# Output-gate slots moved into the head stage, four merge-gate blocks moved behind it

## The chip, the cores and the metric

The kernel runs on the 8 cores of one Trainium2 chip. Cores 0 to 3 own 128 prompt frames each, core 4 the sample, and cores 5 to 7 repeat core 4's work, so that all eight run the same program. The time is that of the slowest core, in microseconds (us), on the device. Engines are named TensorE (PE; PEld is its weight load), VectorE (DVE), ScalarE (ACT), GpSimd (POOL) and SyncE (SP).

## The reference

One layer, D = 2048, all in float32:

```
mod = silu(c) @ ada_w + ada_b -> (shift, scale, gate)       c: one row per sequence
h   = RMSNorm(x) * (1 + scale) + shift
z   = h @ w_in  -> conv input q|k|v, gate A, beta, decay, B: q, k, v, gate B, merge gates mA, mB
o_A = gated delta rule over 64-frame blocks, 8 heads;  o_B = band attention, 8 heads
merged = sigmoid(mA) * (o_A @ w_proj_a) + sigmoid(mB) * (o_B @ w_proj_b)
y = x + gate * (merged @ w_out)
```

The third part of `mod`, called the output gate here, is one row of 2048 numbers: silu(c) times the last 2048 columns of `ada_w`. It isn't needed before the last line. The merge gates are 8 blocks of 512 columns of z (`own` blocks 2 to 9), needed by the two projections.

## The kernel before, in words

Every weight is streamed once, in 576 *slots* of 128 x 512 numbers (256 KB). The list `SLOTS`, made by `weight_slots`, is the order in which TensorE uses them, and every engine walks this list. A slot of kind `unit` or `kv` has up to four *places* (a place is a quarter of it, three matmuls of 512 columns), any other slot one; a `unit` of q has one. The kinds:

- `unit` (96): the conv input of a head, all 512 frames, 12 slots a head. `own` (14 blocks of 16): columns needed for the core's own 128 frames only: gate A (blocks 0, 1), merge gates (2 to 9), q and gate B (10 to 13). `kv` (4 blocks of 16): keys and values of the attention. `gate` (4 blocks of 16): the output gate. `proj_a`, `proj_b`, `out`: the projections.
- The order before: heads 0 to 7, each 12 `unit` slots mixed with 20 `own` slots (56 places a head, `GRID`); `own` 10 and 11; then the `kv` blocks mixed with `own` 12 and 13, the 64 `gate` slots, two after most `kv` slots, and `proj_a`; then `proj_b` and `out`.

**Landing and splitting.** `load(n)` (L482) on SyncE's queue brings slot n into one of 6 landing buffers (`raw`; 10 in the tail), in the order of the list: slot n takes the buffer of slot n - 6, `LAND_BEFORE`. It waits until that slot has been split or, if it is one that isn't split, until TensorE has used it (semaphore `used`, L486 to L487). A slot is split in two float32r parts, so that three fast matmuls give the float32 product: ScalarE writes the high part (`split_hi`, L508), GpSimd or VectorE the low part (`split_lo`, L515; `low_turns` shares them out, 9 of 12 to GpSimd in the heads, 7 in the key/value stage, 2 in the tail). TensorE waits for the low part. `gate` slots aren't split: `gate_slot` (L1805) multiplies the raw float32 slot with `cz`, whose first of 32 columns is silu(c); slot k writes the strip of 32 partitions k % 4 of bank NAT, and each float32 matmul shows as two records. When a gate block of 16 slots is done, VectorE copies the bank to `mrow` (`gate_row`), a matmul with ones adds the strips and spreads the row over all partitions (`gate_spread`), and VectorE adds the bias (`gate_add`); the next block waits for that.

**What sets the order.** Each engine is an in-order list. At slot n an engine first does the splits of `turn_of(n)` (L504): those that `split_ends` (L144) lets in at slot n, up to 3 slots ahead with 6 split buffers, 2 with 4 and 5 with 8. Then, place by place, `run` does the steps due there. The steps of a head come from the table `STEP`, written by hand: a place counted from the head's start, and since a head has 56 places but its steps reach to 124, two or three heads overlap (place 74 of a head is place 18 of the next). The steps that matter here: `gbc` (GpSimd, place 36, `g_wide`, L1327), which TensorE's `grow` (37, L1516) waits for, behind `nat0` (37); `q_turn` (TensorE, 74); `qT` (ScalarE, 77), which `intra` (TensorE, 78, L1600) waits for; `cin0` and `w` (ScalarE, 22 and 79); `u` (TensorE 81, ScalarE 83, L601), which `sa0` (TensorE, 84, L1616) waits for; `sb1` (TensorE, 91), `k_evac` (ScalarE, 37).

**Banks.** PSUM banks 0 and 1 take the units, 2 and 3 alternate for `own` 0 to 11, bank 4 (NAT) serves the steps of the heads, `own` 12 and 13, the gates and `proj_a`. In the key/value stage a `kv` block fills banks 0 to 3 and is evacuated by ScalarE and VectorE (L678, L1064) before the next begins.

Of the kernel before, what the change touches and what calls it, by code (L numbers as in the profile page):

```python
# [24 lines left out]
P = 128  # L25
# [4 lines left out]
OWN = slice(N - P, N)  # L30
KT = D // P
# [22 lines left out]

def weight_slots():
# [23 lines left out]
    for c in range(4):  # L79
        end = 24 + 8 * c  # L80
        counts[end] -= 1
        counts[end + 1] += 1
# [47 lines left out]
for at, (what, b, *_) in enumerate(SLOTS):  # L130
    if not SPLIT[at]:
        PART.append(None)
        PART_BEFORE.append(-1)
        PLACES.append(4)
        continue
    count = 8 if at > WINDOW_END else 6 if what == "unit" or (what == "own" and b < 12) else 4
# [92 lines left out]
def constants():  # L229
# [7 lines left out]
    out[PAIR] = -1.0 * ((r % CH // 2 == c % CH // 2) & (r % CH > c % CH))  # L237
# [21 lines left out]
gate_row gate_ps gate_sb gb_load mrg_a mrg mT_ps m_hi m_lo x_tail0 x_tail1 y_sb y_out0 y_out1 cs_ps cs_sb cs_out  # L259
# [18 lines left out]
def hybrid_layer(nc, io):  # L278
    ctx = ExitStack()
    with ctx:  # L280
# [26 lines left out]
        cz = sb("cz", [P, KT, 32])  # L307
# [14 lines left out]
        ones = sb("ones", [P, P])  # L322
# [73 lines left out]

        K_AT, V_AT = [end_of("kv", 0), end_of("kv", 2)], [end_of("kv", 1), end_of("kv", 3)]
# [136 lines left out]
        def _(act):  # L534
# [116 lines left out]
            def own_exp(b):  # L651
                def go():
                    z = ps[:, 2 + b % 2 if b < 12 else NAT, :]
# [249 lines left out]
        def _(dve):  # L903
# [134 lines left out]
            def own_part(b):  # L1038
                def go():
                    dve.wait_ge(s["own_free"], b + 1)  # L1040
# [102 lines left out]
            def gate_row(c):  # L1143
# [51 lines left out]
            steps += [(end_of("gate", c), gate_row(c)) for c in range(4)] + [(end_of("gate", c) + 4, gate_add(c)) for c in range(4)]  # L1195
# [47 lines left out]
            dve.memset(ones[:, :], 1.0)  # L1243
# [6 lines left out]
            dve.tensor_copy(cz[:, :, 0], cv[:, :]).then_inc(s["cond"], 1)  # L1250
# [65 lines left out]
        def _(pool):  # L1316
# [53 lines left out]
            def q_square(g):  # L1370
                def go():
# [4 lines left out]
                    pool.wait_ge(s["own_free"], 11 + 2 * g)  # L1376
# [111 lines left out]
        def _(pe):  # L1488
# [497 lines left out]
```

## Time and profile before

| | us |
|---|---|
| median of the 3 runs shown | 1113.78 |
| lowest and highest of them | 1110.22 and 1200.2 |
| profiled execution, time | 1105.75 |
| profiled execution, span of the slowest core (4) | 1104.0 |
| spans of the eight cores | 1088.1 to 1104.0 |
| TensorE busy | 986.5 |
| GpSimd busy | 557.0 |
| VectorE busy | 500.3 |
| ScalarE busy | 458.9 |

The stages of the profiled execution: until about 186 us the modulation (`ada_w`, bound by the transfers of 512 KB tiles), 186 to about 684 the eight heads and the end of the last one, 684 to 950 the key/value stage with the attention, then the projections. In the page's 40 slices of 27.6 us, TensorE's busy tenths, its granted clock (tenths of 2.4 GHz) and the transfers' share read so:

```profile
PE   1686758999999999999999998999998997998876
...
PEclk9998968999999999999999999999999999999999
DMA  9899923554546555545555467666765556578996
```

A 9 is 90% or more. The busy time of TensorE is modelled from pipelined matmuls; where two records overlap, their durations add to more than the time they take together, and rows of the order in time merge records of one line: a row "885.99 1.02 ... x2" is two records that start at 885.99 and end 1.02 us later. "[0.88 <-DVE kB L1156]" behind a row is the idle time of the engine just before it and what ended it.

### The profile page before, as it was taken

The page shows a single profiled execution, that of the slowest core. Times are in us where ns is not written, and L with a number is a line of the kernel's source. Part 1 is how long each engine was busy: PE and PEld are TensorE (multiplying, and loading weights), DVE is VectorE, ACT ScalarE, POOL GpSimd, SP SyncE. Part 2 cuts the span into 40 slices and gives each one's busy share as a digit, 9 for nine tenths or more (in the row PEclk, how much of TensorE's full clock was granted, in tenths as well). Part 3 has the DMA queues.
Part 4 walks back from the last instruction along what each step waited for, and adds up shares of the span by engine and source line. Part 5 has one row for each costly group of instructions (what it writes and reads, how often), then busy time and mean ns, then how long its engine had stood idle before and what let it go on. Part 6 is the DMA issues. An engine that isn't in the chain of part 4 may idle for free.

```text
span 1104.0 us, 16746 instructions; the slowest of 8 cores (1088.1 to 1104.0 us)
## 1 busy us (share of the span) xinstructions
PE 986.5 (89%) x6264; PEld 705.6 (64%) x6264; DVE 500.3 (45%) x891; ACT 458.9 (42%) x999; POOL 557.0 (50%) x529
## 2 busy tenths in 40 slices
PE   1686758999999999999999998999998997998876
PEld 0222135778787878878787876886555654786644
DVE  1012264545546354454546366336411116538966
ACT  1231123636354455445454556353312113446663
POOL 2002254866667585857667588467412126633221
PEclk9998968999999999999999999999999999999999
DMA  9899923554546555545555467666765556578996
GB/s 252 253 322 285 329 74 96 158 142 125 158 125 159 143 135 134 154 124 134 149 134 156 126 186 217 169 189 198 183 213 156 173 169 190 145 212 246 265 304 198
DMA packets 137605, 200.97 MB, mean 182 GB/s; under 512 B 11293, under 2 KB 63766, under 8 KB 136884
## 3 DMA queue, kind: packets, MB, share of 16 engines
q1 hardware_dynamic: 129024, 184.59, 58.6%
q10 hardware_dynamic: 8052, 14.66, 4.4%
q0 software_dynamic: 448, 0.65, 0.5%
q8 instruction: 50, 0.82, 0.3%
q14 instruction: 31, 0.25, 0.1%
HBM read 197.20 MB, written 2.66 MB: 181 GB/s over the span
## 4 chain that ended last, share of the span: by engine, by line
PE 63%; DMA 16%; DVE 8%; POOL 6%; issue 4%; ACT 2%; SPq 1%; ACTq 0%; POOLq 0%; DVEq 0%
PE ps L1816 26%; PE ps L1840 15%; DMA wide_raw<-in_ada_w 9%; POOL wlo L520 3%; PE ps L1801 2%; DMA gA<-in_w_out 2%; DMA raw<-in_w_in 2%; PE ps L1492 2%; PE ps L1811 2%; PE ps L1539 2%; DVE wlo L520 2%; PE ps L1569 2%; PE ps L1835 2%; PE ps L1555 2%; PE ps L1629 1%
## 5 line engine op out<-in xcount | busy, mean ns | idle before, releaser
L520 POOL TENSOR_TENSOR wlo<-raw,whi 128x512 fp32r<-128x512 f32 x213 | 290.4, 1374 | 256.7 <-ACT whi L513 256.3
L1816 PE MATMUL ps<-whi,H 128*128 128x512 f32 x892 | 325.7, 413 | 22.2 <-POOL wlo L520 7.2
L513 ACT ACTIVATE whi<-raw 128x512 fp32r<-128x512 f32 x340 | 207.9, 631 | 215.7 <-DMA raw<-in_w_in 117.1
L1816 PEld LDWEIGHTS ps<-whi,H 128*128 128x128 f32 x892 | 168.7, 189 | 90.7 <-issue 25.7
L520 DVE TENSOR_TENSOR wlo<-raw,whi 128x512 fp32r<-128x512 f32 x127 | 112.0, 887 | 182.7 <-ACT whi L513 182.0
L1816 PE MATMUL ps<-wlo,H 128*128 128x512 f32 x446 | 176.0, 395 | 0.0
L1840 PE MATMUL ps<-H,whi 128*128 128x512 f32 x352 | 119.2, 420 | 0.0
L520 POOL TENSOR_TENSOR Ol<-raw,Oh 128x512 fp32r<-128x512 f32 x69 | 93.3, 1361 | 43.6 <-ACT Oh L513 43.5
L1801 PE MATMUL ps<-wide_raw,cz 128*32 128x512 f32 x256 | 70.7, 719 | 47.0 <-DMA wide_raw<-in_ada_w 45.4
L1816 PEld LDWEIGHTS ps<-wlo,H 128*128 128x128 f32 x446 | 84.8, 190 | 12.4 <-issue 0.7
L1460 POOL TENSOR_TENSOR H<-xT,H 128x512 fp32r<-128x512 f32 x16 | 23.3, 1471 | 122.3 <-ACT H L819 122.3
L1840 PE MATMUL ps<-H,wlo 128*128 128x512 f32 x176 | 70.4, 400 | 0.0
L1840 PEld LDWEIGHTS ps<-H,whi 128*128 128x128 f32 x352 | 62.6, 194 | 11.8
L513 ACT ACTIVATE Oh<-raw 128x512 fp32r<-128x512 f32 x96 | 58.6, 633 | 24.8 <-DMA raw<-in_w_in 15.1
L1801 PEld LDWEIGHTS ps<-wide_raw,cz 128*32 128x32 f32 x256 | 10.6, 117 | 88.5 <-DMA wide_raw<-in_ada_w 77.8
L1816 PE MATMUL ps<-Oh,H 128*128 128x512 f32 x132 | 54.0, 422 | 0.6 <-POOL Ol L520 0.6
L1840 PE MATMUL ps<-H,Oh 128*128 128x512 f32 x160 | 53.6, 416 | 0.0
L1008 DVE TENSOR_TENSOR Vn<-U,ps 64x128 f32<-64x128 f32 x64 | 18.2, 284 | 57.2 <-PE ps L1616 56.9
L1811 PE MATMUL ps<-raw,cz 128*32 128x512 f32 x128 | 36.9, 604 | 3.5 <-DVE kB L1156 3.5
L1016 DVE SCALAR_TENSOR_TENSOR St<-St,glb,ps 128x128 f32<-128x128 f32 x64 | 22.1, 345 | 38.2 <-PE ps L1629 37.9
L1840 PEld LDWEIGHTS ps<-H,wlo 128*128 128x128 f32 x176 | 34.0, 193 | 8.0
L591 ACT COPY Tm<-ps 128x256 f32<-128x256 f32 x32 | 11.9, 373 | 65.0 <-PE ps L1539 65.0
(301 smaller groups left out, 1630.7 us busy)
## 6 DMA issues: line engine op xcount, KB each, us to landing
raw<-in_w_in SPq DMA_DIRECT2D x384, 256.0 KB, 3.3
wide_raw<-in_ada_w SPq DMA_DIRECT2D x64, 512.0 KB, 9.4
raw<-in_ada_w SPq DMA_DIRECT2D x64, 256.0 KB, 3.7
raw<-in_w_out SPq DMA_DIRECT2D x40, 256.0 KB, 7.6
raw<-in_w_proj_a SPq DMA_DIRECT2D x24, 256.0 KB, 5.1
raw<-in_w_proj_b SPq DMA_DIRECT2D x20, 256.0 KB, 4.7
sig<-in_x ACTq DMA_DIRECT2D x4, 1024.0 KB, 12.0
gA<-in_w_out SPq DMA_DIRECT2D x12, 256.0 KB, 7.4
```

Source lines behind the costliest of these rows:

```text
L513: act.activation(by_block(part(n, 0)), by_block(landing(n)), ACT.Copy).then_inc(s["hi"], 1)
L520: eng.tensor_tensor(by_block(part(n, 1)), by_block(landing(n)), by_block(part(n, 0)).bitcast(F32), ALU.subtract).then_inc(s[sem], 1)
L1016: stt(S, S, glb[:, n % 2, h, t:t + 1], ps[:, STA, P:2 * P], ALU.mult, ALU.add).then_inc(s["ss_new"], 1)
L1460: pool.tensor_tensor(Hl[:, k, :], xT[:, k, :], Hh[:, k, :].bitcast(F32), ALU.subtract).then_inc(s["h_lo"], 1)
L1492: return pe.transpose(out, in_, eye[0:k, 0:k])
L1539: ins = mm(ps[r, b, t * CH:(t + 1) * CH], src[r, t, :], eye[r, r], start=True, stop=True)
L1555: ins = mm(ps[r, LEV, t * CH:(t + 1) * CH], Mn[r, t, :], Sm[r, t, :], start=True, stop=True)
L1569: ins = mm(ps[r, LEV, (T + t) * CH:(T + t + 1) * CH], Tm[r, t, :], X[r, t, :], start=True, stop=True)
L1801: ins = mm(ps[32 * j:32 * j + 32, 2 * (c % 2) + half, :], cz[:, k, :], wide_raw[:, m % ADA_RING, half * SLOT:(half + 1) * SLOT], start=k = ...
L1811: mm(ps[32 * j:32 * j + 32, NAT, :], cz[:, k, :], landing(n), start=k < 4, stop=k >= KT - 4).then_inc(s["used"], 1)
L1816: ins = mm(out, x, part(n, low), start=first and m == 0, stop=final and m == 2)
L1840: ins = mm(ps[:, ui % 2, :], part(n, low)[:, w], x[:, k, :], start=k == 0 and m == 0, stop=k == KT - 1 and m == 2)
```

## The change

The 64 `gate` slots go into the heads, eight a head in two groups of four. The `own` blocks 6 to 9 (four merge gates) go out of the heads, behind `own` 12 and 13 in the key/value stage, in the places of the gates. All `gate` slots accumulate into bank 3: `cz` grows to 35 columns with silu(c) in column 3, and `gate_slot` of block c takes the window that puts it into column c, so that block c lands in row c of each strip. `own` blocks of the heads all use bank 2, those of the key/value stage bank 4. One copy of the bank (`gate_rows`) replaces four; four matmuls with a selecting matrix (`pick`, made from spare columns of the constant `PAIR`) spread the four rows, in the stretch of `proj_a` 3 and `proj_b` instead of after each gate block. In `split_ends` the lead counts split slots only, and a slot may be let in before TensorE has used the holder of its landing buffer, if that holder is one that is split; else from the slot after the holder on. Some steps of the chain over the blocks of a head (`st1` to `st3`, `sb1`, `sa2` to `sb3` and their partners on VectorE) are due up to two places earlier or later.

```diff
@@ weight_slots
-    fill = [slot for b in range(10) for slot in block("own", b)]
+    own = [slot for b in OWN_ORDER[:6] for slot in block("own", b)]
+    gates = [slot for c in range(4) for slot in block("gate", c)]
     for h in range(HEADS):
-        slots += mixed([("unit", h, u, c) for u in range(3) for c in range(4)], fill, [2] * 8 + [1] * 4)
+        fill = []
+        for kind in "oooo" "gggg" "oo" "gggg" "oooooo":
+            fill.append((own if kind == "o" else gates).pop(0))
+        slots += mixed([("unit", h, u, c) for u in range(3) for c in range(4)], fill, [2, 2, 4, 0, 2, 4, 0, 2] + [1] * 4)
     slots += block("own", 10) + block("own", 11)
-    fill = block("own", 12) + block("own", 13)
-    for c in range(4):
-        fill += block("gate", c)
+    fill = [slot for b in OWN_ORDER[8:] for slot in block("own", b)]
...
+OWN_ORDER = (0, 1, 2, 3, 4, 5, 10, 11, 12, 13, 6, 7, 8, 9)
+def own_bank(b):
+    return 2 if b < 6 or b == 10 else 3 if b == 11 else 4
...
@@ split_ends
-        while end < len(SLOTS) and end <= n + LEAD[PLACES[n]] and PART_BEFORE[end] < n:
+        while end < len(SLOTS) and sum(SPLIT[n + 1:end + 1]) <= LEAD[PLACES[n]] and PART_BEFORE[end] < n and (LAND_BEFORE[end] < n or SPLIT[LAND_BEFORE[end]]):
...
@@ STEP, VectorE and TensorE
-        ... "vn1": 89, "st1": 92, "vn2": 94, "st2": 96, "vn3": 97, "st3": 100,
+        ... "vn1": 89, "st1": 91, "vn2": 95, "st2": 97, "vn3": 99, "st3": 101,
-        ... "sa1": 88, "sb1": 91, "sa2": 93, "sb2": 95, "sa3": 97, "sb3": 99,
+        ... "sa1": 88, "sb1": 90, "sa2": 94, "sb2": 96, "sa3": 98, "sb3": 100,
...
@@ VectorE: one copy, then a pick for each row
-                    dve.wait_ge(s["used"], LAST_SLOT["gate", c] + 1)
-                    if c:
-                        dve.wait_ge(s["gate_ps"], c)
-                    dve.tensor_copy(mrow[:, :], ps[:, NAT, :]).then_inc(s["gate_row"], 1)
+            def gate_rows():
+                dve.wait_ge(s["used"], LAST_SLOT["gate", 3] + 1)
+                dve.tensor_copy(mrow[:, :], bank(3)).then_inc(s["gate_row"], 1)
+            def gate_pick(c):
+                def go():
+                    if c:
+                        dve.wait_ge(s["gate_ps"], c)
+                    dve.tensor_copy(pick[:, :], con[:, PAIR, CH + c:CH + c + 1].to_broadcast([P, P])).then_inc(s["gate_pick"], 1)
...
-            steps += [(end_of("gate", c), gate_row(c)) for c in range(4)] + [(end_of("gate", c) + 4, gate_add(c)) for c in range(4)]
+            steps.append((end_of("gate", 3), gate_rows))
+            steps += [(SPREAD + 6 * c, gate_pick(c)) for c in range(4)] + [(SPREAD + 6 * c + 4, gate_add(c)) for c in range(4)]
...
@@ TensorE
-                    pe.wait_ge(s["gate_row"], c + 1)
-                    mm(bank(NAT), ones[:, :], mrow[:, :], start=True, stop=True).then_inc(s["gate_ps"], 1)
+                    pe.wait_ge(s["gate_pick"], c + 1)
+                    if c:
+                        pe.wait_ge(s["gate_sb"], c)
+                    else:
+                        pe.wait_ge(s["mrg_a"], 3)
+                    mm(bank(NAT), pick[:, :], mrow[:, :], start=True, stop=True).then_inc(s["gate_ps"], 1)
-            steps += [(end_of("gate", c) + 3, gate_spread(c)) for c in range(4)]
+            steps += [(SPREAD + 6 * c + 2, gate_spread(c)) for c in range(4)]
...
             def gate_slot(n, c, k):
                 if k == 0 and c == 0:
-                    pe.wait_ge(s["own_free"], 14)
-                if k == 0 and c:
-                    pe.wait_ge(s["gate_sb"], c)
+                    pe.wait_ge(s["ada_row"], 8)
                 j = k % 4
-                mm(ps[32 * j:32 * j + 32, NAT, :], cz[:, k, :], landing(n), start=k < 4, stop=k >= KT - 4).then_inc(s["used"], 1)
+                mm(ps[32 * j:32 * j + 32, 3, :], cz[:, k, 3 - c:35 - c], landing(n), start=c == 0 and k < 4, stop=c == 3 and k >= KT - 4,
+                   skip_group_check=True).then_inc(s["used"], 1)
@@ own
-                if k == 0 and 2 <= b < 12:
-                    pe.wait_ge(s["own_free"], b - 1)
-                if k == 0 and b == 12:
+                if k == 0 and b == 11:
+                    pe.wait_ge(s["gate_row"], 1)
+                elif k == 0 and b == 12:
                     pe.wait_ge(s["u_sb"], HEADS)
-                if k == 0 and b == 13:
-                    pe.wait_ge(s["own_free"], 13)
+                elif k == 0 and b:
+                    pe.wait_ge(s["own_free"], OWN_ORDER.index(b))
```

## Rows read from the trace of the kernel before

**Rows 1.** The page's head and its engine shares, whole span.
```profile
span 1104.0 us, 16746 instructions; the slowest of 8 cores (1088.1 to 1104.0 us)
...
PE 986.5 (89%) x6264; PEld 705.6 (64%) x6264; DVE 500.3 (45%) x891; ACT 458.9 (42%) x999; POOL 557.0 (50%) x529
```

**Rows 2.** Stretches: length; PE, PEld, DVE, ACT, POOL busy; TensorE clock, DMA share, GB/s.
```profile
431.00:492.00 61.00, 60.85 (x523) 49.26 (x522) 30.39 (x63) 29.99 (x75) 41.64 (x42) 1.00 0.53 139
...
760.00:790.00 30.00, 28.24 (x117) 16.65 (x116) 18.51 (x34) 7.85 (x17) 19.22 (x20) 1.00 0.76 211
...
992.00:1040.00 48.00, 40.69 (x203) 31.75 (x202) 44.33 (x62) 31.89 (x60) 16.87 (x11) 1.00 0.91 263
```

**Rows 3.** Order in time, 885 to 890: start, us, engine, line; gates.
```profile
885.99 1.02 PE L1811 MATMUL ps<-raw,cz 128*32 128x512 f32 x2 [0.88 <-DVE kB L1156]
...
887.04 1.42 SPq L492 DMA_DIRECT2D raw<-in_ada_w  x2
...
889.92 1.06 PE L1811 MATMUL ps<-raw,cz 128*32 128x512 f32 x6
```

**Rows 4.** Who TensorE waited for, 760 to 945: us, times, longest.
```profile
PE ps L1811 <- DVE kB L1156: 3.5, 3, 1.7
```

**Rows 5.** In time, around three waits; then two stretches as in Rows 2.
```profile
769.81 0.50 PE L1816 MATMUL ps<-whi,H 128*128 128x512 f32 x1 [1.11 <-POOL wlo L520]
...
837.16 0.47 PE L1816 MATMUL ps<-whi,H 128*128 128x512 f32 x1 [2.67 <-DVE vB L1064]
...
917.03 0.63 ACT L513 ACTIVATE whi<-raw 128x512 fp32r<-128x512 f32 x1 [8.49 <-DMA raw<-in_w_in]
...
919.73 0.47 PE L1816 MATMUL ps<-whi,H 128*128 128x512 f32 x1 [4.17 <-DVE kB L1064]
...
838.00:842.00 4.00, 4.00 (x12) 2.76 (x10) 0.00 (x0) 0.37 (x1) 4.00 (x4) 0.58 0.21 79
...
920.00:925.00 5.00, 5.00 (x14) 3.39 (x12) 1.98 (x4) 0.79 (x2) 4.20 (x4) 0.66 0.58 182
```

**Rows 6.** DMA issues, KB, us to landing: 427 to 428, then 247 to 615.
```profile
raw<-in_w_in SPq DMA_DIRECT2D x1, 256.0 KB, 2.6
...
raw<-in_w_in SPq DMA_DIRECT2D x192, 256.0 KB, 3.2
```

**Rows 7.** Order in time around `gbc` and `grow` of one head.
```profile
443.64 1.29 POOL L520 TENSOR_TENSOR Ol<-raw,Oh 128x512 fp32r<-128x512 f32 x1 [1.05 <-ACT Oh L513]
...
444.89 1.04 POOL L1327 TENSOR_TENSOR kn<-con,gg 128x512 f32<-128x512 f32 x1
...
445.87 0.60 PE L1492 MATMUL ps<-con,aT 128*128 128x128 f32 x4
...
446.30 1.00 PE L1516 MATMUL ps<-con,kn 128*128 128x64 f32 x8
```

**Rows 8.** Who TensorE waited for, head stage, 186 to 640.
```profile
PE ps L1516 <- POOL kn L1327: 0.7, 1, 0.7
```

**Rows 9.** Order in time in one head, between two places and around `sa0`.
```profile
434.18 0.62 PE L1840 MATMUL ps<-H,whi 128*128 128x512 f32 x2
...
434.87 0.40 PE L1840 MATMUL ps<-H,whi 128*128 128x512 f32 x1
...
436.66 0.59 ACT L601 COPY U<-ps 128x512 f32<-128x512 f32 x1 [0.82 <-PE ps L1590]
...
438.52 0.38 PE L1616 MATMUL ps<-St,wq 128*128 128x128 f32 x2
```

**Rows 10.** A stretch, a wait of 945 to 1104, two single operations.
```profile
700.00:730.00 30.00, 30.00 (x140) 24.05 (x140) 10.61 (x19) 13.22 (x25) 17.26 (x15) 1.00 0.64 176
...
PE ps L1816 <- DVE wlo L520: 6.7, 9, 1.9
...
842.65 0.69 DVE L1156 TENSOR_TENSOR kB<-ps,kB 128x512 f32<-128x512 f32 x1 [5.04 <-PE ps L1727]
...
456.75 0.61 ACT L660 ACTIVATE sig<-ps 128x512 f32<-128x512 f32 x1
```

More of the change, by code:

```diff
@@ L78, in weight_slots @@
     counts = [2] * 52 + [1] * 8 + [0] * 4
[L79 to L82, printed above, removed]
     slots += mixed([slot for b in range(4) for slot in block("kv", b)], fill, counts) + fill
@@ L133 @@
         PART_BEFORE.append(-1)
-        PLACES.append(4)
+        PLACES.append(6)
         continue
-    count = 8 if at > WINDOW_END else 6 if what == "unit" or (what == "own" and b < 12) else 4
+    count = 8 if at > WINDOW_END else 6 if what == "unit" or (what == "own" and own_bank(b) < 4) else 4
     turn = sum(SPLIT[:at]) % count
@@ L236, in constants @@
     out[BLOCK] = same
-    out[PAIR] = -1.0 * ((r % CH // 2 == c % CH // 2) & (r % CH > c % CH))
+    out[PAIR] = np.where(c < CH, -1.0 * ((r % CH // 2 == c % CH // 2) & (r % CH > c % CH)), r % 32 == c - CH)
     out[ROWS_A] = (r < CH) & (c >= 0)
@@ L306, in hybrid_layer @@
         vecT = sb("vecT", [P, 2, P])
-        cz = sb("cz", [P, KT, 32])
+        cz = sb("cz", [P, KT, 35])
         gz = [P, HEADS, T]
@@ L321, in hybrid_layer @@
         mrow = sb("mrow", [P, SLOT])
-        ones = sb("ones", [P, P])
+        pick = sb("pick", [P, P])
         rows = sb("rows", [P, 2, P])
@@ L394, in hybrid_layer @@
         xo, yo = kB[:, 1, 2:4, :], vB[:, 0, 0:2, :]
+        SPREAD = end_of("proj_a", 2) + 2
         K_AT, V_AT = [end_of("kv", 0), end_of("kv", 2)], [end_of("kv", 1), end_of("kv", 3)]
@@ L652, in go @@
                 def go():
-                    z = ps[:, 2 + b % 2 if b < 12 else NAT, :]
+                    z = ps[:, own_bank(b), :]
                     act.wait_ge(s["used"], LAST_SLOT["own", b] + 1)
@@ L1039, in go @@
                 def go():
-                    dve.wait_ge(s["own_free"], b + 1)
+                    dve.wait_ge(s["own_free"], OWN_ORDER.index(b) + 1)
                     at = SLOT * (b in SECOND)
@@ L1171, in go @@
                         dve.wait_ge(s["mT_ps"], j)
+                    else:
+                        dve.wait_ge(s["own_free"], OWN_ORDER.index(9) + 1)
                     link(stt(m1[:, :], sig[:, 4 + j, :], 1.0, bank(PROJ_BANK[j % 2]), ALU.add, ALU.mult))
@@ L1242, in _ @@
             dve.memset(onec[:, :], 1.0)
-            dve.memset(ones[:, :], 1.0)
             dve.memset(mhalf[:, :], -0.5).then_inc(s["mhalf"], 1)
@@ L1249, in _ @@
             dve.wait_ge(s["cond"], COND_STEP["cT"])
-            dve.tensor_copy(cz[:, :, 0], cv[:, :]).then_inc(s["cond"], 1)
+            dve.tensor_copy(cz[:, :, 3], cv[:, :]).then_inc(s["cond"], 1)
             def x_norm(t, k):
@@ L1375, in go @@
                         pool.wait_ge(s["pt_ps"], 4)
-                    pool.wait_ge(s["own_free"], 11 + 2 * g)
+                    pool.wait_ge(s["own_free"], OWN_ORDER.index(10 + 2 * g) + 1)
                     q = qB[:, SLOT * g:SLOT * (g + 1)]
@@ L1846, in own @@
                     pe.wait_ge(s["ada_row"], 8)
-                if k == 0 and 2 <= b < 12:
-                    pe.wait_ge(s["own_free"], b - 1)
-                if k == 0 and b == 12:
+                if k == 0 and b == 11:
+                    pe.wait_ge(s["gate_row"], 1)
+                elif k == 0 and b == 12:
                     pe.wait_ge(s["u_sb"], HEADS)
-                if k == 0 and b == 13:
-                    pe.wait_ge(s["own_free"], 13)
+                elif k == 0 and b:
+                    pe.wait_ge(s["own_free"], OWN_ORDER.index(b))
                 if b == 0:
                     pe.wait_ge(s["h_lo"], k + 1)
-                three(ps[:, 2 + b % 2 if b < 12 else NAT, :], Hh[:, k, OWN], Hl[:, k, OWN], n, k == 0, k == KT - 1).then_inc(s["used"], 1)
+                three(ps[:, own_bank(b), :], Hh[:, k, OWN], Hl[:, k, OWN], n, k == 0, k == KT - 1).then_inc(s["used"], 1)
             def kv(n, b, k, t):
@@ L1860, in kv @@
                     pe.wait_ge(s["conv_done"], 3 * HEADS)
-                    pe.wait_ge(s["own_free"], 12)
+                    pe.wait_ge(s["own_free"], OWN_ORDER.index(11) + 1)
                 if k == 0 and b and t == 0:
@@ L1871, in proj_a @@
                 if k == 0 and j == 0:
-                    pe.wait_ge(s["gate_sb"], 4)
+                    pe.wait_ge(s["own_free"], OWN_ORDER.index(9) + 1)
                 if k == 0 and j in (1, 2):
```

8 lines of the change are left out of this document (4 added, 4 removed), and 8 rows, old and new, of the table STEP.

## The prediction

> **What bounds the kernel now.** I read the page's engine shares first, then the table of stretches, then who waited for whom, and last the order in time where the change touches it. TensorE is busy 986.5 of 1104.0 us [rows 1], so the question is where it is not. The stretches answer it [rows 2]. In the head stage it is busy 60.85 of 61.00 us, a head, at the full granted clock: nothing there waits, and VectorE, ScalarE and GpSimd sit at 30, 30 and 42 us. In the key/value stage it idles 1.8 of 30 us; near the end, from 992 to 1040, it idles 7.3, with VectorE at 44.33 of 48.00. So before this change TensorE's own work sets the head stage, and each us that a head gains or loses there goes to the end, eight times over.
>
> **What the change is worth on TensorE.** The 64 gate slots cost by the group, not by the slot. One gate alone (two records) is busy 1.02 us, three in a row 1.06 [rows 3]. They write different strips of 32 partitions and run side by side. Counting the order of the code, the kernel before has 35 such groups (25 pairs, 8 single, 2 of three): a step of a head or of the attention falls between the others. After, the "groups of four" sit at places 16 to 19 and 34 to 37 of each head, and TensorE's steps `q_turn` (place 74 is 18 of the next head) and `sb1` (90 is 34) fall inside them: 2 fours, 14 threes, 14 single, 30 groups. Five groups less at 1.0 us are 5 us, not the 16 that whole fours would give. The 64 `own` slots and their splits only change places. I take -5; bounds 0 and -9 (a single gate beside a small transpose may cost more or less than one in a row).
>
> Here a rule speaks against the gain. The rows show three gates in 1.06 us against 1.02 for one [rows 3]. The Trainium skill, "TensorE: Matmul & The Clock Gate", section "Measured speedup vs the span model", gives 2.38 times for three column tiles, by which a three would take 1.2 us and the gain of 5 would be an estimated 2 to 3. The trace disagrees; I keep the row.
>
> **What goes away in the key/value stage.** The chain last slot, copy of the row, spreading matmul, addition, next gate: 3.5 us of waits on VectorE's addition [rows 4]. ScalarE's split behind a transfer, with the evacuation queued behind it, at the end of the third block: TensorE stopped at 915.56 (919.73 less 4.17), the split began at 917.03 [rows 5]; a transfer that need not wait for a gate's use should be in time, 1.5 us. Together -5, bounds 0 and -8.
>
> **What is added: the landing buffer that a gate holds.** This decides. `load(n)` refills one of six buffers. Before, in the heads, the buffer is free once its slot is split, well ahead of TensorE. A gate slot isn't split, so its buffer is free only when TensorE has used it, and the load of the slot six later starts then. The new condition in `split_ends` lets that later slot's split stand in the second gate's turn (place 35), before TensorE can use it, and the engines are in order. Computed from the code, in each of the eight heads this split's low part falls to GpSimd, and `gbc` (L1327), place 36, is behind it. TensorE's `grow` (L1516), at place 37, waits for `gbc`.
>
> From the start T of the first gate of that group: its end and SyncE's issue, 1.05 (885.99 to 887.04 [rows 3]); landing 3.0 after the issue (2.6 in a quiet us, 3.2 the median of the heads [rows 6]); high part 0.63 on ScalarE; low part 1.29 on GpSimd; `gbc` 1.04 [rows 7]. Together T + 7.0. TensorE gets there at T + 2.7: two groups of gates 2.05, `sb1` 0.2, `nat0` 0.43 (445.87 to 446.30 [rows 7]). Wait: 4.3 us a head, 34 in eight; bounds 3.2 and 5.5 a head, 26 and 44. Nothing hides it: before, `gbc` ended at 445.93 and `grow` began at 446.30, 0.4 us of slack [rows 7], and of all eight only one `grow` waited for it, 0.7 us [rows 8]. VectorE isn't in it; ScalarE's `k_evac` is queued behind the same split but ends before `gbc` does.
>
> The group at place 16 does the same more mildly. ScalarE holds the splits of the slots six behind its first two gates, with `qT` (place 21), `cin0` (22) and `w` (23) queued behind. From that group's start `qT` would be done at 1.05 + 0.35 (a second issue) + 3.0 + 0.63 + 0.5 (under the 0.59 of the wider copy of `u` [rows 9]) = 5.5 us; `intra` wants it after two groups of gates, 2.05, `q_turn` 0.2, `w` 0.9 (under the 1.00 of L1516's eight records) and three places of 0.69 (434.18 to 434.87 [rows 9]), at 5.2. The unit's end also moves from place 21 to 23 while `sa0` stays at 28. Before, the copy of `u`, behind that unit's evacuation and its tanh, ended at 437.25 and `sa0` began at 438.52: 1.3 us of slack [rows 9], of which two places take 1.4. I take 1.0 a head, 8 in all; bounds 0 and 16.
>
> **The clock.** After TensorE's two idle times in the key/value stage, 2.67 us before 837.16 and 4.17 us before 919.73, the granted clock was 0.58 in the 4 us from 838 and 0.66 in the 5 us from 920: a spell at 1.2 GHz, the lower of the two levels, that lost 1.7 us each time (0.42 x 4, 0.34 x 5 [rows 5]). The shorter wait of 1.11 us before 769.81 was not followed by one: its stretch has 1.00 [rows 2, 5]. Eight new waits of 4.3 us: 8 x 1.75, +14; bounds 0 and 18.
>
> **Smaller terms.** GpSimd gets 37 more splits in the key/value stage (103 against 66, from the code). It is busy 19.22 of 30.00 us from 760 on, where the attention starts [rows 2]; that stretch holds some 5.5 key/value slots, each of which brings two more splits, 7 in 12 of them on GpSimd at 1.29: 8 us more, nine tenths full, in order, with a lead of two splits. The stretch from 700 to 730 has the same density of splits and TensorE is busy 30.00 of 30.00 [rows 10]. I take +5, bounds 0 and 15. The four row additions and four `pick` copies now stand in the `proj_b` stretch, 0.69 each for an addition (L1156) and less for a `pick` of a quarter of the columns, at most 5.5 us of VectorE in all, where TensorE already waits 6.7 us for its splits [rows 10]: +3, bounds 0 and 5. The three row copies saved were hidden. `own` block 10 follows block 5 in the same bank, and waits for one ScalarE evacuation, 0.61 (L660 [rows 10]), and its place in the queue: +1, bounds 0 and 2. The memset, the wider `cz` and the constant columns: nothing, ahead of anything that waits (the start is bound by transfers).
>
> **Sum:** -5 - 5 + 34 + 8 + 14 + 5 + 3 + 1 = +55 us. The profiled execution took 1105.75 us (span 1104.0), 4.5 below the lowest run shown and 8 below their median, 1113.78. That gives 1160.75 for a like execution; I say 1160.
>
> **Rivals.**
> *A: the wait comes, the clock stays.* For it: gates and transposes keep some activity right before, and the two spells seen are only two. 1105.75 + 41 = 1147, own range 1136 to 1156.
> *B: the load is in time or `gbc` isn't held* (the turn is not as I read it, or the landing hides). Then -5 - 5 + 5 + 3 + 1 = -1 and some of the 8: 1105 to 1113, say 1108; no change. Against it: the 8.5 us that ScalarE waited for a transfer at 917.03, with the evacuation behind it [rows 5], shows the same order at work before.
> *C: faster.* GpSimd's relief in the heads and the denser gates pay on TensorE, the single gates next to small transposes cost much less than 0.95, and the key/value stage loses its waits wholly: -9 - 8 and, at 0.5 us for 14 single gates, -7: 1082. It decides only if `grow` waits under 0.3 us a head.
> *D: worse.* Besides the forecast, GpSimd can't keep up from 760 to 800 and at the block ends: the upper bound of that term and as much again at the two block ends, +20: 1180.
>
> **Chances.** Forecast 0.50 (own range 1147 to 1172), A 0.27, B 0.15, C 0.04, D 0.04. Of this kernel a difference under about 2%, 22 us, can't be told from none. Slower by over 2% is above 1136: forecast, D and nearly all of A, 0.80; within 2%: B and a bit of A, 0.16; faster 0.04. Range 1128 to 1176: it holds the forecast and A with their bounds (the short landing included) and leaves out B, C and D.
>
> **What would show it.** In the waits of TensorE a row "PE ps L1516 <- POOL kn L1327" with 8 times and about 34 us; ScalarE's split waiting for a transfer once in each head just before; the span of a head (about 61 us before, as the stretches are cut [rows 2]) at about 67 and TensorE busy well under 60 of it; granted clock in the head stretches 0.95 to 0.97 where it was 1.00; L1600 waiting for ScalarE under 1 us a head; no wait on L1156 in the gates. In the key/value stage no stretch should idle over 3 us more than before. I am wrong if that L1516 row stays under 5 us, or if the clock in the heads remains 1.00.

## The result and the profile after

The changed kernel took 1177.6 us, median of 4 runs (1170.54 to 1181.88), against 1112.0 for the kernel before in the same session: ratio 1.060, 95% interval 1.052 to 1.068. It is slower, as forecast, by 66 us where 55 had been said; 1177.6 lies 1.6 us above the upper end of the range. The profiled execution is the highest of the four, 1181.88, 76 us over the profiled one of before. In some executions, whatever the kernel, the cores of one die show a lower granted clock and the time is some per cent longer; ratios leave these out (the 1200.2 us of before and the 1249.52 us of e4 are two of them).

The page of after, head and engine shares, and the granted clock in 40 slices of 29.5 us:

```profile
span 1179.7 us, 16746 instructions; the slowest of 8 cores (1156.5 to 1179.7 us)
...
PE 1023.6 (87%) x6264; PEld 732.7 (62%) x6264; DVE 511.1 (43%) x901; ACT 463.9 (39%) x999; POOL 550.2 (47%) x519
...
PEclk9888869898988989899998989999999999999998
```

The number of TensorE's instructions is that of [rows 1], and yet it is busy 37 us more. A busy time that grows with no instruction added points to the clock, and the clock's row agrees: an 8 stands in 13 of the slices, eight of them from slice 8 to 25, the heads, where before had nines alone. TensorE lost at both ends, in waits and in slower matmuls.

Who TensorE waited for, whole span: us, times, longest.

```profile
PE ps L1528 <- POOL kn L1339: 33.0, 8, 6.5
PE ps L1831 <- POOL wlo L527: 19.4, 13, 3.1
...
PE ps L1831 <- DVE wlo L527: 6.2, 7, 1.8
PE ps L1612 <- ACT wq L622: 5.3, 6, 2.6
```

L1528 is `grow` (L1516 before; L1518 in e4 and e5), L1339 is `gbc`, L1612 is `intra`, L1831 the `own` and `kv` slots, L1855 the `unit` slots, L1825 the gates. The row that the forecast named is there with its 8 times and 33.0 us, where [rows 8] had 0.7. One of the eight, in order of time:

```profile
552.08 1.04 PE L1825 MATMUL ps<-raw,cz 128*32 128x512 f32 x2
...
553.06 0.49 PE L1641 MATMUL ps<-Vn,kg 128*128 128x128 f32 x2
553.16 7.46 SPq L499 DMA_DIRECT2D raw<-in_w_in  x8
...
553.48 1.06 PE L1825 MATMUL ps<-raw,cz 128*32 128x512 f32 x6
...
554.47 0.66 PE L1504 MATMUL ps<-con,aT 128*128 128x128 f32 x4
556.08 0.63 ACT L520 ACTIVATE whi<-raw 128x512 fp32r<-128x512 f32 x1 [5.60 <-DMA raw<-in_w_in]
...
556.78 1.26 POOL L527 TENSOR_TENSOR wlo<-raw,whi 128x512 fp32r<-128x512 f32 x1 [4.94 <-ACT whi L520]
...
558.00 1.04 POOL L1339 TENSOR_TENSOR kn<-con,gg 128x512 f32<-128x512 f32 x1
...
559.10 1.97 PE L1528 MATMUL ps<-con,kn 128*128 128x64 f32 x8 [3.97 <-POOL kn L1339]
```

Read it downward. The group's first gate starts at 552.08. When it is done, SyncE issues the transfer into its buffer (553.16). The transfer lands at 556.08, where ScalarE's split, which had waited 5.60, begins. GpSimd's low part follows at 556.78, behind it `gbc` at 558.00, behind that `grow` at 559.10. That is 7.0 us after the gate, and TensorE had stood since 555.13. The gate group is also seen broken: one gate, `sb1`, three gates.

Stretches of after: the microseconds behind that wait, and one whole head (columns as in [rows 2]).

```profile
558.00:560.00 2.00, 0.91 (x4) 0.91 (x5) 0.00 (x0) 0.74 (x2) 2.00 (x3) 0.64 0.98 322
560.00:562.00 2.00, 2.00 (x8) 1.81 (x9) 0.00 (x0) 0.00 (x0) 1.68 (x5) 0.50 0.82 235
562.00:564.00 2.00, 2.00 (x8) 1.61 (x7) 0.74 (x3) 0.31 (x2) 0.34 (x2) 0.50 0.17 64
564.00:566.00 2.00, 2.00 (x9) 1.62 (x8) 0.28 (x2) 1.52 (x6) 0.85 (x2) 0.66 0.00 0
566.00:568.00 2.00, 2.00 (x11) 1.70 (x10) 1.94 (x4) 0.00 (x0) 1.22 (x2) 1.00 0.00 0
...
490.00:558.00 68.00, 63.88 (x514) 47.67 (x514) 29.07 (x61) 25.56 (x67) 34.23 (x36) 0.95 0.44 126
```

After the wait TensorE ran at 1.2 GHz, the lower of its two levels, until about 565.4: 0.36, 0.50, 0.50 and 0.34 of two us each, 3.4 us of clock. The spell had begun at about 558.5, when TensorE still stood, so some 3.1 us of it fell on TensorE's work. That is the second half of the price of one wait, and nearly twice the 1.75 that the forecast gave it.

The stages, as medians over the eight cores of each profiled execution (us). "First" is the first `gbc`; "7 heads" from there to the last `gbc`; then to VectorE's first evacuation of the key/value stage; "kv" from there to its evacuation of the third of the four blocks; then to the first merge of `proj_b`, and to the end. For e4 and e5 the true `gbc` is taken, behind the extra ones:

```
                          first 7 heads  to kv     kv  to proj   tail  span
before                    200.1  427.0   130.1  156.6    99.2    84.3  1096.1
after                     202.6  479.7   135.8  160.8   104.6    84.6  1168.6
e1_gbc_early              196.2  450.7   138.2  160.9   104.1    83.6  1135.6
e2_later_turn             197.9  452.8   135.3  160.8   104.6    83.2  1134.7
e3_whole_fours            199.4  441.9   134.1  161.2   104.1    83.6  1127.2
e4_before_idle4           206.6  478.6   132.6  156.2    99.6    84.1  1156.8
e5_before_idle2           205.6  451.0   131.4  154.8    98.7    84.7  1124.5
e6_eight                  199.4  426.4   135.4  160.9   104.2    83.5  1110.5
e7_eight_whole            199.2  412.1   133.9  160.6   104.3    84.2  1093.8
e8_eight_whole_share      197.9  412.7   134.3  159.8   101.2    86.1  1092.7
e9_before_eight           202.6  427.0   130.4  155.0    98.7    85.5  1101.1
e10_before_eight_share    206.6  427.0   131.5  156.3   100.9    85.4  1105.7
e11_share4                204.8  414.3   134.0  156.1   101.4    84.8  1095.5
```

The "7 heads" column moves by tens of us between kernels. On the cores of one kernel it agrees within 0.2 us in before and 7 us in after, and within 16 us in e8, so it is the sharpest gauge here. It holds 52.7 of the 72.5 us of after; behind the heads 15.6 were added, and the start, which is bound by transfers, varies (medians of parts need not add up to the median of the span).

### The profile page after: what moved, and what is told of

Same layout as the page of the kernel before. It is cut to its first block, busy times and chain, and to the rows that moved or that the text cites. A ratio compares the mean times of both kernels' runs of the same rounds, so it can differ in the third digit from the quotient of the medians.

```text
span 1179.7 us, 16746 instructions; the slowest of 8 cores (1156.5 to 1179.7 us)
## 1 busy us (share of the span) xinstructions
PE 1023.6 (87%) x6264; PEld 732.7 (62%) x6264; DVE 511.1 (43%) x901; ACT 463.9 (39%) x999; POOL 550.2 (47%) x519
## 4 chain that ended last, share of the span: by engine, by line
PE 60%; DMA 16%; DVE 9%; POOL 7%; issue 4%; ACT 2%; SPq 1%; ACTq 0%; POOLq 0%; DVEq 0%
PE ps L1831 24%; PE ps L1855 14%; DMA wide_raw<-in_ada_w 8%; DMA raw<-in_w_in 5%; POOL wlo L527 3%; PE ps L1817 2%; PE ps L1551 2%; DMA raw<-in_w_out 2%; PE ps L1504 2%; PE ps L1850 2%; PE ps L1581 2%; DVE H L527 2%; PE ps L1567 2%; PE ps L1628 1%; DVE wlo L527 1%
## 5 line engine op out<-in xcount | busy, mean ns | idle before, releaser
L1831 PE MATMUL ps<-whi,H 128*128 128x512 f32 x924 | 328.9, 414 | 25.5 <-POOL wlo L527 17.2
L520 ACT ACTIVATE whi<-raw 128x512 fp32r<-128x512 f32 x362 | 223.6, 632 | 284.2 <-DMA raw<-in_w_in 148.6
L1831 PEld LDWEIGHTS ps<-whi,H 128*128 128x128 f32 x924 | 177.3, 192 | 76.5 <-POOL wlo L527 25.0
L527 DVE TENSOR_TENSOR wlo<-raw,whi 128x512 fp32r<-128x512 f32 x146 | 137.0, 945 | 174.8 <-ACT whi L520 174.3
L1831 PE MATMUL ps<-wlo,H 128*128 128x512 f32 x462 | 183.9, 398 | 0.0
L1855 PE MATMUL ps<-H,whi 128*128 128x512 f32 x448 | 164.2, 450 | 0.0
L527 POOL TENSOR_TENSOR Ol<-raw,Oh 128x512 fp32r<-128x512 f32 x55 | 76.7, 1401 | 74.9 <-ACT Oh L520 74.8
L1831 PEld LDWEIGHTS ps<-wlo,H 128*128 128x128 f32 x462 | 89.1, 193 | 15.6 <-issue 1.7
L1855 PEld LDWEIGHTS ps<-H,whi 128*128 128x128 f32 x448 | 84.1, 210 | 20.8 <-issue 6.7
L1855 PE MATMUL ps<-H,wlo 128*128 128x512 f32 x224 | 94.5, 422 | 0.0
L1855 PEld LDWEIGHTS ps<-H,wlo 128*128 128x128 f32 x224 | 46.2, 206 | 11.3
L520 ACT ACTIVATE Oh<-raw 128x512 fp32r<-128x512 f32 x74 | 45.7, 630 | 11.0 <-DMA raw<-in_w_in 10.6
L1528 PE MATMUL ps<-con,kn 128*128 128x64 f32 x64 | 15.7, 428 | 33.0 <-POOL kn L1339 33.0
L1831 PE MATMUL ps<-Oh,H 128*128 128x512 f32 x100 | 42.5, 438 | 0.3
L981 DVE TENSOR_TENSOR X<-ps,con 128x256 f32<-128x256 f32 x40 | 16.9, 423 | 51.5 <-PE ps L1567 51.4
```

The source lines that it names most:

```text
L520: act.activation(by_block(part(n, 0)), by_block(landing(n)), ACT.Copy).then_inc(s["hi"], 1)
L527: eng.tensor_tensor(by_block(part(n, 1)), by_block(landing(n)), by_block(part(n, 0)).bitcast(F32), ALU.subtract).then_inc(s[sem], 1)
L1831: ins = mm(out, x, part(n, low), start=first and m == 0, stop=final and m == 2)
L1855: ins = mm(ps[:, ui % 2, :], part(n, low)[:, w], x[:, k, :], start=k == 0 and m == 0, stop=k == KT - 1 and m == 2)
```

## The experiments

**e1: `gbc` ahead of the late split.** One place in GpSimd's table:

```diff
-        "gbc": 36,
+        "gbc": 33,
```

> The changed kernel with one number edited: gbc on GpSimd due at place 33 instead of 36, ahead of the first gate of its group. Theory (the queue of GpSimd, and the clock after the wait): grow's waits on gbc, 33.0 us in 8 in the profile after, fall under 3 us, the clock spells behind them (0.95 in a head's stretch, 3.4 us a head) go too, a head goes from 68.2 to about 61, the kernel gains 50 to 60 us: 1115 to 1130 us, ratio to before 1.00 to 1.02. ScalarE's split of the slot behind the gate still waits for its transfer, with k_evac behind it, and L1612 still waits for qT, 0.7 us a head. Rival 1 (the clock is low because of the gates' narrow matmuls, not of the wait): the waits go, the clock stays at 0.95 in the heads, gain only about 33 us: 1140 to 1150. Rival 2 (the landing is what binds, whatever is queued where): the wait moves to another row, k_norms' chain to knT or a split's low part, and the gain is under 20 us.

1145.5 us, ratio 1.032 (1.024 to 1.040): half of the loss is gone, and the forecast of 1115 to 1130 was missed. The waits say what came instead:

```profile
PE ps L1831 <- POOL wlo L527: 20.2, 15, 3.1
PE ps L1641 <- DVE Vn L1015: 18.9, 12, 3.0
...
PE ps L1612 <- ACT wq L622: 3.4, 4, 1.8
...
PE ps L1528 <- POOL kn L1339: 1.2, 1, 1.2
```

`grow` waits once, 1.2 us, but `sb1` (L1641) does in its place, for VectorE's `vn`: 18.9 us where after had 0.8. The time lies in the range of the first rival, but its mechanism isn't there: one head of the profiled core (409 to 477) has 0.95 and the next (477 to 545) 1.00, with the same gates in both. The waits moved to another row, as the second rival said, though with more gained than its 20 us. My reading is that the late transfer holds every queue that has a split in its turn; take one step out of its way, and the next one behind it is what TensorE misses. e6 tests it.

**e2: no split ahead of the transfer's due time.** In `split_ends` a slot whose buffer a gate held may be let in three slots later:

```diff
-... (LAND_BEFORE[end] < n or SPLIT[LAND_BEFORE[end]]):
+... (LAND_BEFORE[end] < n - 3 or SPLIT[LAND_BEFORE[end]]):
```

> The changed kernel with one condition of split_ends edited: a slot whose landing buffer a gate holds is let in from the fourth slot after that gate instead of the next (place 38 or 20 instead of 35 or 17), so that gbc and qT are no longer behind its transfer. Theory: no waits on gbc, no waits on qT (L1612, 5.3 us in 6 in the profile after), clock back to 1.00 in the heads: 1108 to 1122 us, ratio to before 0.995 to 1.01; a little better than the kernel with gbc early. Rival (a later split comes too late for TensorE, which has a lead of three slots): the wait moves to the rows of the low part, over 2 us a head, and the time stays above 1125. Rival (clock by the gates themselves): clock stays under 0.97 in a head's stretch, 1135 to 1150.

1145.34 us, ratio 1.032 (1.026 to 1.038); expected 1108 to 1122, missed again. Waits, then one place in time:

```profile
PE ps L1831 <- POOL wlo L527: 22.0, 15, 3.1
PE ps L1641 <- DVE Vn L1015: 15.9, 28, 1.2
```

```profile
471.60 1.16 ACT L520 ACTIVATE Oh<-raw 128x512 fp32r<-128x512 f32 x2
...
472.28 0.69 DVE L527 TENSOR_TENSOR Ol<-raw,Oh 128x512 fp32r<-128x512 f32 x1 [2.57 <-ACT Oh L520]
...
472.89 0.27 DVE L1015 TENSOR_TENSOR Vn<-U,ps 64x128 f32<-64x128 f32 x1
...
473.21 0.49 PE L1641 MATMUL ps<-Vn,kg 128*128 128x128 f32 x2 [1.15 <-DVE Vn L1015]
```

VectorE stood 2.57 us at a low part whose high part was late, with `vn` behind it and TensorE behind `vn`. I read this so: the splits come in a burst now, since six buffers leave little between the landing and the need, and what is short is the buffer. Other orders of the steps were not tried. The waits are short (0.6 us on average), and the stretch from 409 to 473 of the profiled core had the clock at 1.00; other cores had a spell or two in their heads.

**e3: e2 with the steps moved out of the gate groups**, so that all sixteen groups are whole fours:

```diff
-        "st1": 91, "vn2": 95, "st2": 97, "vn3": 99,
+        "st1": 94, "vn2": 96, "st2": 98, "vn3": 100,
...
-        "q_turn": 74, ... "sb1": 90, "sa2": 94, "sb2": 96, "sa3": 98, "sb3": 100,
+        "q_turn": 75, ... "sb1": 93, "sa2": 95, "sb2": 97, "sa3": 99, "sb3": 101,
```

> As the kernel with the later turn, and TensorE's q_turn moved from place 74 to 75, sb1 from 90 to 93, with st1 to sb3 one or two places later, so that no step stands inside a group of four gates: 16 groups instead of 30. Theory (gates cost by the group, 1.0 us each): 14 us less than the kernel with the later turn, minus up to 0.4 us a head where sa2 or sa4 now wait for VectorE: 1097 to 1108 us, ratio to before about 0.985 to 0.995. Rival (column strips: four side by side cost more than three, or the group isn't what costs): under 5 us apart.

1136.13 us, ratio 1.023 (1.018 to 1.028): 9 us under e2, a little less than expected, and above the absolute range, since e2's waits remain (L1641 13.0 us in 23).

**e4 and e5: the wait alone.** The kernel before, with no gate in its heads, and 4 or 2 extra passes of `gbc` on GpSimd ahead of the true one:

```diff
+                for _ in range(4):
+                    link(pool.tensor_tensor(gbc[:, :, :], const(BLOCK), wide(gg[:, h, :]), mul))
                 pool.tensor_tensor(gbc[:, :, :], const(BLOCK), wide(gg[:, h, :]), mul).then_inc(s["gbc"], 1)
```

> The kernel before with GpSimd writing gbc four times more in each head (1.04 us each, linked), so that grow waits some 3.8 to 4.2 us with no gate near. It measures what a wait of that length costs beyond itself. Theory (the wait brings the clock down for twice as long as I took, 6.8 us at the lower level, 3.4 us lost): 8 x (4 + 3.4) = +59, 1165 to 1175 us, clock of a head's stretch 0.95. Rival (the narrow matmuls of the gates ahead of the wait lengthen the spell, and dense work ahead of it gives the 3.4 us spell, 1.7 us lost, that I took): 8 x 5.7 = +46, 1150 to 1160, clock 0.97. Rival (no spell without gates): +32, 1140 to 1146, clock 1.00.

> The kernel before with gbc written twice more in each head, so that grow waits about 2 us, half of the wait in the kernel with four more. It measures how the clock's loss depends on the length of the wait: four more gave 7.9 us a head for a wait of 4.2, 3.7 lost to the clock. Theory (a shorter wait doesn't bring the clock down): a head takes 61.0 + 2.0 = 63.0 us, clock 1.00, 1120 to 1126 us. Rival (the loss is in proportion): 64.7 us a head, clock 0.97 to 0.98, 1133 to 1140.

With four passes, the waits, and the stretches from 0.35 us before the end of one of them:

```profile
PE ps L1518 <- POOL kn L1329: 33.6, 8, 5.2
```

```profile
417.00:419.00 2.00, 1.65 (x8) 1.65 (x8) 0.00 (x0) 0.00 (x0) 1.83 (x4) 0.50 0.00 0
419.00:421.00 2.00, 2.00 (x7) 1.61 (x7) 0.55 (x2) 1.05 (x5) 1.84 (x5) 0.50 0.50 131
421.00:423.00 2.00, 2.00 (x7) 1.68 (x6) 0.35 (x1) 0.88 (x3) 1.92 (x3) 0.50 0.08 7
423.00:425.00 2.00, 2.00 (x10) 1.65 (x9) 0.46 (x2) 0.00 (x0) 0.49 (x2) 0.93 0.39 125
```

The wait is that of after, 33.6 against 33.0 us, with the gates far away. The profiled execution took 1178.92 us, above the 1165 to 1175 expected, but it is the only one to go by, and cores 2 and 3, the two longest, had a clock of 0.81 from 837 to 996 where the six others had 0.98 or 0.99. So the heads are the gauge. Seven of them took 478.6 - 427.0 = 51.6 us more, 7.4 a head. The waits of the second to the eighth head are 28.4 us, 4.1 each, and 3.3 a head is left. The lower clock accounts for nearly all of that: the spell here lasts from 416.5 to 423.3, 6.8 us as in after, 5.9 of it behind the wait's end at 417.35, which costs 3.0.

With two passes:

```profile
PE ps L1518 <- POOL kn L1329: 15.5, 8, 3.0
```

```profile
468.00:470.00 2.00, 2.00 (x13) 1.71 (x13) 0.56 (x2) 1.22 (x5) 1.56 (x3) 0.84 0.00 0
470.00:472.00 2.00, 2.00 (x7) 1.69 (x6) 0.35 (x1) 1.42 (x5) 1.84 (x5) 0.50 0.49 130
472.00:474.00 2.00, 2.00 (x9) 1.63 (x8) 0.25 (x1) 0.00 (x0) 1.92 (x3) 0.80 0.03 10
```

Time 1137.32 us, ratio 1.028 (1.020 to 1.035). The seven heads are 451.0 - 427.0 = 24.0 us longer, 3.4 a head: 1.8 of waiting (12.5 us in the second to the eighth) and 1.6 left for the clock. The three stretches above lose 0.32, 1.00 and 0.40: one spell of 3.4 us, 1.7 lost. It is so on all eight cores: a spell of 3.4 us within 2 us behind the wait in each of the seven heads, with TensorE at work throughout it, where e4 has 6.8 us. (The first head's wait, of 3.0 us, had no spell behind it on seven of the eight cores; that is open too.) My theory was that a wait of 2 us is free of this. It fell, and the rival stands: the loss is there and smaller.

**e6: two more landing buffers in the heads, nothing else.** The changed kernel, with the ring of the heads at eight (two buffers in memory that only the heads use):

```diff
-RAW, RAW_MORE = 6, 12
+RAW, RAW_MORE = 6, 14
-LAND_IN = {"middle": range(RAW), ...
+LAND_IN = {"heads": (*range(RAW), 12, 13), "middle": range(RAW), ...
...
+        raw2 = sb("raw2", [P, 2, SLOT], where=heads)
+        start_raw += [raw2[:, 0, :], raw2[:, 1, :]]
```

> The changed kernel with eight landing buffers instead of six for the slots of the heads (two more, in memory that only the later attention uses); STEP and everything else as changed. A slot whose buffer a gate held is then loaded long before its split is due. Theory (the root is the buffer a gate holds; the waits on gbc, on qT and, in the two kernels that dodged them, on VectorE's Vn all come from splits that wait for such a transfer): all three go, the clock of a head's stretch is 1.00, a head takes 60.5 to 62 us against 68.2 in the changed kernel, 64.4 with the later turn and 61.0 before: 1118 to 1130 us. Rival (the waits on Vn are VectorE's own order after the steps were moved): L1641's waits stay near 16 us and the time near 1143.

1122.41 us, ratio 1.014 (1.008 to 1.020), as expected. The waits of TensorE, with those on the heads' steps below the first:

```profile
PE ps L1834 <- POOL wlo L530: 18.8, 12, 3.1
...
PE ps L1644 <- DVE Vn L1018: 3.3, 9, 0.8
...
PE ps L1531 <- POOL kn L1342: 0.7, 1, 0.7
```

`grow` (here L1531) is back at one wait of 0.7 us, the very row of [rows 8], `intra` has none, and seven heads take 426.4 us where after took 479.7 and before 427.0. The 53 us that the heads had lost, waits and clock together, are gone with nothing edited but the buffers: the held buffer was their cause. That 426.4 is so near 427.0 doesn't say that the gates cost nothing there; they stand in the place of `own` slots, and this run doesn't part the two. What is left over before, 14 us, lies behind the heads.

**e7: e6 with e3's whole fours.**

> Eight landing buffers in the heads, and q_turn and sb1 (with st1 to sb3) moved out of the groups of four. Theory: 8 to 9 us below the kernel with eight buffers alone, as the same edit gave with the later turn (1145 to 1136): 1108 to 1120 us, ratio to before 1.00 to 1.012; what is left above before is the key/value stage and the spreading, 10 to 14 us. Rival: without the late transfers the small steps hide between the gates and the edit gives nothing.

1109.71 us, ratio 1.001 (0.998 to 1.005): level with before, and 12.7 us under e6 where 8 to 9 had been expected. A group in time, and a stretch as long as a head:

```profile
441.14 1.07 PE L1828 MATMUL ps<-raw,cz 128*32 128x512 f32 x8
```

```profile
450.00:509.00 59.00, 58.29 (x514) 44.74 (x514) 28.53 (x61) 25.51 (x67) 34.63 (x36) 1.00 0.51 147
```

Four gates take 1.07 us. The seven heads fell from 426.4 to 412.1, 2.04 a head, so a broken four costs a good us over a whole one. In e2's trace a group broken by `sb1` shows why:

```profile
459.05 1.04 PE L1825 MATMUL ps<-raw,cz 128*32 128x512 f32 x2
460.02 0.49 PE L1641 MATMUL ps<-Vn,kg 128*128 128x128 f32 x2
460.44 1.06 PE L1825 MATMUL ps<-raw,cz 128*32 128x512 f32 x6
461.43 0.66 PE L1504 MATMUL ps<-con,aT 128*128 128x128 f32 x4
```

From the start of the first gate to the step behind the last are 2.38 us: two groups at 0.98, and 0.42 for `sb1` in their midst, which between two `unit` matmuls takes 0.14 (549.45 to 549.59 in after). The Trainium skill, "TensorEngine Tiling (Array Packing)", section "Key Properties", says that a change of tiling mode drains TensorE; the 0.42 and 0.14 agree with it, and these two rows alone don't show that this is the reason.

**e8: e7 with GpSimd's share of the key/value stage's low parts at 5 in 12 instead of 7.**

```diff
-POOL_SHARE = [9, 7, 2]
+POOL_SHARE = [9, 5, 2]
```

> As the kernel with eight buffers and whole groups, and from own block 10 to the end of the key/value stage GpSimd takes 5 of 12 low parts instead of 7. Theory (GpSimd is the late one there, 20 to 22 us of waits on its low parts against 7 before): those waits fall to about 10 and the kernel gains 5 to 12 us: 1100 to 1112 us. Rival (the order of the splits among the attention's steps is what is late, or ScalarE's high parts): the waits move to VectorE's low parts and nothing is gained.

1101.95 us, ratio 0.995 (0.992 to 0.998). Its median is 6.3 us under that of before and 7.8 under e7. The interval leaves out 1, but this is a fourth of the 2% below which differences of this kernel are hard to tell from none. Waits:

```profile
PE ps L1834 <- POOL wlo L530: 11.7, 10, 3.1
PE ps L1834 <- DVE wlo L530: 10.2, 7, 4.2
```

The wait on GpSimd's low parts fell from 19.8 to 11.7, that on VectorE's rose from 7.4 to 10.2.

**e9 and e10: the same two edits on the kernel before.** Eight buffers alone, and eight buffers with share 5.

> The kernel before the change, with eight landing buffers instead of six in the heads and nothing else. A control for the two runs with eight buffers that came out level with and under the kernel before. Theory (the gates in whole fours earn the gain; the two buffers only remove the waits that the unsplit slots brought): before has no unsplit slot in its heads and TensorE idled there 0.15 us of 61, so nothing to gain: ratio 0.995 to 1.005, seven heads 425 to 429 us as in before. Rival (two more buffers help by themselves, since transfers run further ahead): ratio 0.985 to 0.993, and seven heads or the stretch behind them 5 us or more shorter than in before.

> The same control, with the key/value stage's low parts shared 5 of 12 to GpSimd instead of 7 of 12, as in the version of the changed kernel that beat the kernel before. Theory: in before GpSimd's low parts kept TensorE waiting there only 7.2 us (L1811 and the like), against 19.8 in the changed kernel, so the new share gives back at most 3 us: ratio 0.995 to 1.003, 5 us or more above the changed kernel with eight buffers, whole fours and the same share. Rival (the gain of that version lies in the share, whatever the place of the gates): ratio 0.985 to 0.993, level with it or under it.

e9: 1114.94 us, ratio 0.999 (0.996 to 1.003). e10: 1120.29 us, ratio 1.004 (1.000 to 1.008). Neither edit gives anything without the moved gates, so the gain of e8 isn't theirs alone. Against e10, which differs by the change and the whole fours, e8 stands at 0.995 / 1.004 = 0.991, about 10 us; the two ratios come from two sessions, and with their intervals this is an estimate. (e10's ratio came out a hair above the 1.003 expected. Its wait on VectorE's low parts is 10.0 us where before had 7.5.)

**e11: e8 with share 4.**

> The changed kernel with eight landing buffers, whole fours and 4 of 12 low parts on GpSimd in the key/value stage (7, then 5 before). Theory (VectorE now has as many waits behind it as GpSimd: 10.2 us on its low parts against 11.7): the next slot moved costs as much as it gives, 1098 to 1106 us, the wait on GpSimd's low parts 8 to 11 us and that on VectorE's 11 to 15. Rival (GpSimd is still the one that sets the stage): 1094 to 1097 us, ratio 0.988 or less.

1104.82 us, median of 4, ratio 0.988 (0.981 to 0.996). The median is that of the theory, the ratio touches the rival's, and the interval overlaps e8's. The waits, 15.5 us on GpSimd's low parts and 7.5 on VectorE's in the profiled execution, went against both. Whether 4 is better than 5 stays open.

## Why the prediction was right in kind and too small in size

- **The landing buffer held by a gate: right.** Named row, 8 times, 33.0 us against 34; the order in time went as worked out (gate to `grow` 7.0 us); TensorE reached it 3.05 us after the gate instead of 2.7. e6 shows that it is the cause, by taking it away alone.
- **The clock: this is the step that failed.** "8 x 1.75, +14; bounds 0 and 18", read from [rows 5]. The rows show 3.1 us of TensorE's work lost behind one wait of after, and e4 3.0 behind one and 3.3 a head with no gate near: about 25 us for eight, outside my bounds. I had taken the two spells in the trace, of 3.4 us each, as the price of any spell. The first of them, seen finer:

```profile
838.00:840.00 2.00, 2.00 (x8) 1.60 (x7) 0.00 (x0) 0.37 (x1) 2.00 (x3) 0.67 0.41 158
840.00:842.00 2.00, 2.00 (x6) 1.16 (x4) 0.00 (x0) 0.00 (x0) 2.00 (x2) 0.50 0.00 0
842.00:844.00 2.00, 1.12 (x4) 0.14 (x2) 0.69 (x1) 0.00 (x0) 0.18 (x1) 0.98 0.00 0
```

  It began at about 838.7, behind the wait's end, and was over at about 842.1. TensorE worked on until 842.61 and stood only then, so it isn't the next wait that ended the spell. The other ran from 920.6 to 924.0, and TensorE worked on to 925.17. e5 and e4 show what the length goes with in the second to eighth head: behind waits of 1.7 to 2.1 us each spell was 3.4 us long, behind waits of 3.9 to 4.7 us 6.8 us, on every core. The wait's length isn't all of it: 4.17 us before 919.73 had a spell of 3.4, and e5's first wait of 3.0 mostly none. What else decides is not settled; no run tried it. That the two were only two, from another stage, was reason for a wider upper bound.
- **The group at place 16: direction right, size 8, measured 5.3** (L1612, in 6 of the heads). Rival A, the wait with no spell, is out: 0.95 in the head's stretch.
- **The gates: -5, too good.** The count of 30 groups holds. A broken four was priced as two groups of 1.0 in place of one; e6 against e7 shows 2.04 a head for the two groups of a head where the count gave 14 more groups than sixteen whole ones in eight heads, 1.75 a head. That is 2 to 3 us (e7 moved more steps than the two, so this is an estimate). The warning I had quoted, 2.38 times for three column tiles (the Trainium skill, "TensorE: Matmul & The Clock Gate", section "Measured speedup vs the span model"), doesn't match here: four gates in 1.07 us against 1.02 to 1.04 for one.
- **The key/value stage: -5 and +5, together too good.** The waits on L1156 and on the evacuations [rows 4, 5] are gone, 10 us, more than the 5 counted. But L1831 waits 19.4 us for GpSimd's low parts where before had 7.2, +12 instead of +5; 16.8 of it stands between 745 and 1025. The block end where the attention starts:

```profile
835.00:865.00 30.00, 22.14 (x79) 15.76 (x79) 18.62 (x31) 8.56 (x15) 24.58 (x22) 0.89 0.61 148
```

  GpSimd is busy 24.58 of 30 us, TensorE idles 7.9 and the clock is 0.89, another 3.3 us. I had said that no stretch there would idle over 3 us more than before; the like of this one in before, from 760, idled 1.8 [rows 2]. So that sign failed, and rival D's mechanism was in play beside the forecast's, with the term still within its bound of 15. e8 confirms the queue: a smaller share for GpSimd takes 8 us off that row. The last term, the additions in `proj_b`, was +3 and is nothing: the tail is 84.6 against 84.3. The last own blocks and the first evacuation are 5.7 us later, part of which is the eighth head's spell, which comes after its `gbc`; the rest I have not separated.
- **The sum.** With the clock at 25 instead of 14, GpSimd's term at 12, the wait at 33, the smaller ones as measured (group 16, additions, gates) and 5 more saved in the key/value stage, 55 becomes 55 + 11 + 7 - 1 - 3 - 3 + 2 - 5 = 63, against 66 by the medians. The terms are read from one profiled execution each, and those two lie 76 apart; the difference of 13 is not accounted for (clock spells of the key/value stage and chance between executions are candidates, which no run parts), so part of the nearness to 66 is luck. The range was built with 18 as the clock's ceiling, and so ended just too low.

In my own list of what would show it, "a head at about 67" was 68.5 (479.7 / 7), "clock 0.95 to 0.97" was 0.95, and 0.91 in one head, "no wait on L1156" and "L1600 under 1 us a head" held. "TensorE busy well under 60 of it" was wrong: it was busy 63.88 of 68, since matmuls at the lower clock count as busy; the lost clock has to be read from the clock's column.

## What to carry to other kernels

- Before putting work that uses a landing buffer raw among work that is split, count how long each holds the buffer. The held one delays a transfer, the transfer a split, and every in-order queue with that split in it. Moving one victim (e1) or the split (e2) only names the next; one or two more buffers (e6) end it.
- Price a new TensorE wait at the wait plus what the clock takes after it. Here it was 1.8 + 1.6 and 4.1 + 3.3 us, nearly double in both. A spell's length is read from a place like the one where the new wait will stand.
- A change can be sound and its first form slow. The same move, with deeper buffers, unbroken groups and the low parts shared anew, ran at 0.995 of the kernel before (0.992 to 0.998).

## What the runs showed of the hardware

- A TensorE wait of 1.71 us was enough for a spell at 1.2 GHz, and cost 1.6 to 1.7 us more (e5); one of about 4 us cost 3.0 to 3.3 more (e4). Many waits of 0.6 us (e2, 28 of them) left the clock at 1.00 in the stretch read, and the wait of 1.11 us of [rows 5] did too.
- Four float32 matmuls of 32 columns into four strips: 1.07 us, against 1.04 for one.
- A 128 x 128 step of two records takes 0.42 us of TensorE's time between such gates and 0.14 between `unit` matmuls.
- In the second to eighth head the spell behind `grow`'s wait lasted 3.4 us in e5 and 6.8 us in e4, on all eight cores.
